# Gathering two experts' tokens at once: single-pass gathers in a two-layer transformer trunk

## The chip, the cores and the metric

The kernel runs on one core of one Trainium2 chip. The metric is the device time of one execution in microseconds. Engines are named as in the profile: PE is TensorE's matmuls and PEld its weight loads, DVE is VectorE, ACT is ScalarE, POOL is GpSimd, SP issues the big transfers. TensorE's clock is granted at one of two levels, 1.2 or 2.4 GHz; the profile gives the share of 2.4.

## The reference

256 tokens of width 1024 in float32 run through two layers, each a mixer of tokens and a mixer of channels with a norm ahead of each, and a final norm. Layer 0 has dilated window attention and a dense SwiGLU of inner width 3584. Layer 1 has stick-breaking attention and eight SwiGLU experts of the same width, of which each token takes two:

```python
def swiglu(hn, w_gate_up, w_down):
    g, u = jnp.split(hn @ w_gate_up, 2, axis=-1)
    return (jax.nn.silu(g) * u) @ w_down

def moe_swiglu(hn, w_router, w_gate_up, w_down):
    logits = jnp.einsum('bsd,de->bse', hn, w_router, preferred_element_type=jnp.float32)
    top_val, top_idx = lax.top_k(logits, TOP_K)
    top_w = jax.nn.softmax(top_val, axis=-1)
    gates = jnp.sum(jax.nn.one_hot(top_idx, N_EXPERTS, dtype=jnp.float32) * top_w[..., None], axis=-2)
    y = jnp.zeros_like(hn)
    for e in range(N_EXPERTS):
        y = y + gates[..., e:e + 1].astype(hn.dtype) * swiglu(hn, w_gate_up[e], w_down[e])
    return y
```

## The kernel before, in words

**Split products.** Every float32 product of an activation and a weight is made of three single-pass matmuls on values of type float32r: high times high, low times high, high times low (`three`). All weights stream through the core in slabs of 1 MB. SP loads a slab into one of seven raw slots, ACT copies it to `w_hi` (L478), DVE subtracts to get `w_lo` (L749), each into one of three buffers, and PE consumes it. SP may issue the next load into a slot when DVE has finished with it; ACT may write a `w_hi` buffer when PE has freed it. `ahead` in the programs of ACT and DVE is the handling of one slab.

**Order.** Each engine has its own program, written out in order; they meet only at semaphores. So an engine that waits in one step holds back all that stands behind it in its own program.

**Activations.** `norm` (L777 to L788) writes the normed tokens to `hn` in four pieces. `transpose_x` turns them on PE, 16 transposes of 128x128, ACT and DVE split the result into `x_hi` and `x_lo`. Ahead of the dense SwiGLU and of the router and experts, the rows of the weights are loaded four neighbours to a partition (long pieces for the DMA), so the transposes take every fourth column of `hn` (`adjacent_tile`, a step of 16 bytes).

**Experts.** The router gives every token a slot number in each of its two experts. An expert is one item: up to 128 tokens. (Were an expert to have more, the loop would run eight further items; here it runs eight.) For an item, DVE makes `pick`, a 0/1 matrix of tokens by slots (L1015), and `gather` multiplies `hn` by it on PE: for each of eight tiles of 128 features and each of two tiles of tokens one float32 matmul, weight operand 128x128 of `hn`, 128 moving columns of `pick`. The result in banks 6 and 7 is split by ACT and DVE into `g_hi` and `g_lo` (L667, L1024). The item then runs 14 chunks of gate and up (two slabs of 12 matmuls with 512 moving columns each), with SiLU, product, transposes (L1500) and splits of the hidden values between them; then seven groups of the down projection (two slabs each). Each row of the result is scaled by its gate, split to `out_hi` and `out_lo`, and scattered back into `h` during the first chunks of the next item. The gather of the next item stands in PE's program behind group 1 of the down projection; on DVE the picks stand behind group 0. The first gather stands ahead of the loop, behind the router. The gather in the last item is made too, and not used.

The loop is a hardware loop over items on PE, ACT and DVE (L1492, L674, L1057). SP loops over the experts' slabs. The line of every matmul in the profile is L1131, that of the helper.

Of the kernel before, what the change touches and what calls it, by code (L numbers as in the profile page):

```python
# [20 lines left out]
NE = 8  # L21
# [20 lines left out]


def adjacent_tile(k):

    return slice((k // SK) * SK * P + k % SK, (k // SK + 1) * SK * P, SK)
# [50 lines left out]
def trunk(nc, x, mix_norm, ffn_norm, dil_w_in, dil_w_out, sb_w_qkv, sb_w_out, ffn_w_gate_up, ffn_w_down,  # L97
          moe_w_router, moe_w_gate_up, moe_w_down, final_norm, out):
    ctx = ExitStack()
    with ctx:  # L100
# [12 lines left out]
        h = place("h", [P, TT, D])  # L113
        hn = place("hn", [P, TT, D])
# [59 lines left out]
        g_hi = place("g_hi", [P, KT, P], F32R)  # L174
        g_lo = place("g_lo", [P, KT, P], F32R)
# [4 lines left out]
        pick = place("pick", [P, TT, P])  # L180
# [10 lines left out]
        slot_of = place("slot_of", [P, TT, 2 * NE + 1])  # L191
# [4 lines left out]
        turns_i = place("turns_i", [P, 1], I32)  # L196
        ends.append(at[0])
# [4 lines left out]
        def sem(name):  # L202
# [55 lines left out]
        s_routed = sem("routed")  # L258
        s_clear = sem("cleared")
# [19 lines left out]
        ITEM = {s_hi: FFN_SLABS, s_split: FFN_SLABS, s_free: FFN_SLABS, s_pick: 1, s_xg: 2, s_ghi: 2, s_glo: 2,  # L279
                s_msilu: GU_CHUNKS, s_mread: GU_CHUNKS, s_mT: GU_CHUNKS, s_mhi: GU_CHUNKS,  # L280
                s_mlo: GU_CHUNKS, s_outhi: 2, s_outlo[0]: 1, s_outlo[1]: 1,
                s_gate: 1, s_putT: 1, s_put: 1, s_scat: 4, s_added: 4}
# [183 lines left out]
        def _(act):  # L466
# [190 lines left out]
            nc.scalar.activation(lgT[:, :], bank[4][0:2 * NE, 0:T], ACT.Copy).then_inc(s_lgTread, 1)  # L657
            act.wait_ge(s_diff, 1)
# [4 lines left out]
            def tokens_hi():  # L663
                for b in range(2):
                    c[s_xg].step()
                    act.wait_ge(s_xg, c[s_xg].now())
                    nc.scalar.activation(  # L667
                        g_hi[:, 4 * b:4 * b + 4].rearrange("p k s -> p (k s)"), bank[6 + b][:, :],
                        ACT.Copy).then_inc(s_ghi, c[s_ghi].step())

            tokens_hi()
            act.wait_ge(s_routed, 1)
            turns = act.value_load(turns_i[0:1, 0:1], min_val=NE, max_val=2 * NE)
            with act.Fori(0, turns) as item:  # L674
                c.enter(ITEM, item)
                done.enter(item, FFN_SLABS)
                for f in filled:
                    f.enter(item, 16 * FFN_SLABS // RAW)
# [37 lines left out]
                for kg in range(DOWN_GROUPS):  # L716
                    ahead()
                    if kg == DOWN_GROUPS - 1:
                        keep_y(0)
                    ahead()  # L720
                    if kg == 0:
                        hidden_hi(GU_CHUNKS - 1)
                    if kg == 1:
                        tokens_hi()
                    if kg == DOWN_GROUPS - 1:
                        keep_y(1)
                c.leave(ITEM, turns, {s_hi, s_free, s_mread, s_msilu, s_mT, s_mhi, s_putT, s_put, s_xg,
                                      s_ghi, s_outhi})
                done.leave(turns)
                for f in filled:  # L730
                    f.leave(turns)
# [8 lines left out]
        def _(dve):  # L740
# [36 lines left out]
            def norm():  # L777
# [5 lines left out]
                for half in range(2):  # L783
                    cols = slice(half * SN, (half + 1) * SN)
                    for t in range(TT):
                        nc.vector.scalar_tensor_tensor(out=hn[:, t, cols], in0=h[:, t, cols],  # L786
                                                       scalar=rstd[:, t:t + 1], in1=gains[:, cols],
                                                       op0=ALU.mult, op1=ALU.mult).then_inc(s_hn, 1)  # L788
# [106 lines left out]
            norm()  # L895
# [66 lines left out]
            norm()  # L962
# [56 lines left out]
            def tokens_lo():  # L1019
                for b in range(2):  # L1020
                    k = slice(4 * b, 4 * b + 4)
                    c[s_ghi].step()
                    dve.wait_ge(s_ghi, c[s_ghi].now())
                    nc.vector.tensor_tensor(  # L1024
                        g_lo[:, k].rearrange("p k s -> p (k s)"), bank[6 + b][:, :],
                        g_hi[:, k].rearrange("p k s -> p (k s)").bitcast(F32),
                        ALU.subtract).then_inc(s_glo, c[s_glo].step())
# [13 lines left out]
            nc.vector.tensor_scalar(turns_i[:, :], turns_f[:, :], float(NE), None, ALU.add).then_inc(s_routed, 1)  # L1041
            tokens_lo()
# [11 lines left out]
            turns = dve.value_load(turns_i[0:1, 0:1], min_val=NE, max_val=2 * NE)  # L1054


            with dve.Fori(0, turns) as item:  # L1057
                c.enter(ITEM, item)
# [18 lines left out]
                for j in range(GU_CHUNKS):  # L1077
# [9 lines left out]
                    if j == 3:  # L1087
                        dve.wait_ge(s_putT, c[s_putT].now())
                        for t in range(TT):
                            ins = nc.vector.tensor_scalar(gate_now[:, t:t + 1], ones[:, 0:1],  # L1090
                                                          gate_of[:, t, bass.ds(item, 1)], None, ALU.mult)
# [12 lines left out]
                for kg in range(DOWN_GROUPS):  # L1104
# [8 lines left out]
                    if kg == 0:  # L1113
                        dve.wait_ge(s_putT, c[s_putT].now())
                        pick_tokens(item + 1)
                        c[s_xg].step(2)
                    if kg == 1:
                        tokens_lo()
                c.leave(ITEM, turns, {s_hi, s_split, s_pick, s_xg, s_ghi, s_glo, s_msilu, s_mT, s_mread, s_mhi, s_mlo,
# [6 lines left out]
        def _(pe):  # L1126
# [99 lines left out]
            def transpose_x(cols):  # L1226
                for half in range(2):
                    for t in range(TT):
                        c[s_hn].step()
                        pe.wait_ge(s_hn, c[s_hn].now())  # L1230
                        for k in range(half * SK, (half + 1) * SK):
                            ins = nc.tensor.transpose(bank[k // 2][:, (k % 2) * T + t * P:(k % 2) * T + (t + 1) * P],  # L1232
                                                      hn[:, t, cols(k)], ident[:, :])
# [6 lines left out]
            transpose_x(plain_tile)  # L1240
# [104 lines left out]
            transpose_x(adjacent_tile)  # L1345
# [21 lines left out]
            transpose_x(plain_tile)  # L1367
# [73 lines left out]
            transpose_x(adjacent_tile)  # L1441
# [47 lines left out]
            gather()  # L1489
            pe.wait_ge(s_routed, 1)  # L1490
            turns = pe.value_load(turns_i[0:1, 0:1], min_val=NE, max_val=2 * NE)
            with pe.Fori(0, turns) as item:  # L1492
                c.enter(ITEM, item)
# [11 lines left out]
                c[s_glo].step(2)  # L1505
                pe.wait_ge(s_glo, c[s_glo].now())
                for j in range(GU_CHUNKS):

                    for kh in range(2):
                        b = next_slab()  # L1510
                        for kl in range(SK):
                            k = kh * SK + kl
                            ins = three(bank[j % 2][:, :], (g_hi[:, k], g_lo[:, k]), (w_hi[:, b, kl], w_lo[:, b, kl]),
# [8 lines left out]
                    if j == 4:  # L1522
# [3 lines left out]
                        for t in range(TT):  # L1526
                            nc.tensor.transpose(bank[6][:, t * P:(t + 1) * P], pick[:, t], ident[:, :])
                        for t in range(TT):
                            ins = matmul(bank[6][:, T:T + 1], pick[:, t], gate_now[:, t:t + 1], start=t == 0,
                                         stop=t == TT - 1)  # L1530
                        ins.then_inc(s_putT, c[s_putT].step())
                for kg in range(DOWN_GROUPS):
# [15 lines left out]
                    if kg == 1:  # L1548
                        c[s_put].step()
                        pe.wait_ge(s_put, c[s_put].now())  # L1550
                        gather()
# [26 lines left out]
```

## Time and profile before

| | us |
|---|---|
| median of 3 runs | 1823.48 |
| lowest and highest | 1820.96, 1824.2 |
| span of the profiled execution | 1822.9 |
| PE busy | 1767.5 |
| PEld busy | 1524.4 |
| DVE busy | 1268.7 |
| ACT busy | 1070.3 |
| POOL busy | 48.1 |

The page has no time for the profiled execution apart from its span, which lies within the three measured times. Its mean granted clock is 0.987. The dense stages take the first 750 us, the router some 30, the eight experts the stretch from about 777 to 1806, and the final scatter and norm the rest.

In the profile a matmul's duration is longer than the distance to the next one, since they overlap; the distance between starts is what counts. An fp32 matmul stands as two records. Where a row of the timeline has xN, its second number is the time from the first start to the last end.

### The profile page before, as it was taken

To read this page: it belongs to the slowest core of one execution; us is meant where nothing else is said; L and a number is where in the kernel's file an instruction comes from. 1 tells how busy PE (TensorE), PEld (TensorE's weight loads), DVE (VectorE), ACT (ScalarE), POOL (GpSimd) and SP (SyncE) were. 2 spreads that over 40 slices of the span, in tenths; PEclk is the share of its full clock that TensorE was granted. 3 is DMA by queue.
4 is the path that set the end of the run, shared out by engine and by line. 5 is a ranking of instruction groups with operands and counts; after the bars stand their busy time and mean duration, and the time that the engine had idled before them with its cause. 6 is when DMAs were issued, how large, how long until landed. Compare 5 with 4: busy or idle time off the path is not lost.

```text
span 1822.9 us, 25803 instructions
## 1 busy us (share of the span) xinstructions
PE 1767.5 (97%) x9766; PEld 1524.4 (84%) x9766; DVE 1268.7 (70%) x1096; ACT 1070.3 (59%) x1037; POOL 48.1 (3%) x87
## 2 busy tenths in 40 slices
PE   7999999899999899799999999999999999999997
PEld 7999998799988887578888888888888888888885
DVE  5444454544444544579799798897997997997987
ACT  4444444444433455367677676776776776776765
POOL 1000000011100011100000000000000000000000
PEclk9999999999999999899999999999999999999998
DMA  9534332265555432279999999999999999999992
GB/s 333 175 116 139 116 116 93 74 215 185 185 179 191 150 116 93 82 250 365 305 348 371 310 348 375 307 348 333 349 354 328 348 361 321 348 368 314 348 375 77
DMA packets 384397, 460.73 MB, mean 253 GB/s; under 512 B 7104, under 2 KB 314304, under 8 KB 384336
## 3 DMA queue, kind: packets, MB, share of 16 engines
q1 hardware_dynamic: 383584, 457.21, 75.9%
q0 software_dynamic: 752, 2.65, 0.4%
q8 instruction: 45, 0.74, 0.2%
q14 instruction: 16, 0.13, 0.0%
HBM read 458.78 MB, written 1.05 MB: 252 GB/s over the span
## 4 chain that ended last, share of the span: by engine, by line
PE 95%; DVE 2%; ACT 1%; issue 1%; DMA 0%; DVEq 0%; SPq 0%; ACTq 0%
PE bank L1131 92%; PE bank L1500 1%; PE bank L1267 1%; PE bank L1232 1%; ACT w_hi L478 1%; DMA raw<-in_dil_w_in 0%; DVE w_lo L749 0%; ACT hn L485 0%; DVE newton L770 0%; DVE a_s L851 0%; DVE hn L786 0%; DVE nmax L856 0%; ACT a_s L536 0%; ACT a_pT L546 0%; DVE mean L763 0%
## 5 line engine op out<-in xcount | busy, mean ns | idle before, releaser
L749 DVE TENSOR_TENSOR w_lo<-raw,w_hi 128x2048 fp32r<-128x2048 f32 x436 | 998.3, 2292 | 317.6 <-ACT w_hi L478 302.4
L478 ACT ACTIVATE w_hi<-raw 128x2048 fp32r<-128x2048 f32 x436 | 835.4, 1916 | 214.8 <-PE bank L1131 210.8
L1131 PE MATMUL bank<-w_hi,g_hi 128*128 128x512 f32 x896 | 357.9, 399 | 1.5 <-DVE g_lo L1024 1.5
L1131 PE MATMUL bank<-w_lo,g_hi 128*128 128x512 f32 x896 | 353.0, 394 | 0.0
L1131 PE MATMUL bank<-w_hi,g_lo 128*128 128x512 f32 x896 | 352.0, 393 | 0.0
L1131 PE MATMUL bank<-x_hi,w_hi 128*128 128x256 f32 x960 | 275.7, 287 | 1.5 <-DVE x_lo L795 1.5
L1131 PE MATMUL bank<-x_hi,w_lo 128*128 128x256 f32 x960 | 273.0, 284 | 0.0
L1131 PE MATMUL bank<-x_lo,w_hi 128*128 128x256 f32 x960 | 272.8, 284 | 0.0
L1131 PEld LDWEIGHTS bank<-w_lo,g_hi 128*128 128x128 f32 x896 | 169.0, 189 | 36.3
L1131 PEld LDWEIGHTS bank<-w_hi,g_hi 128*128 128x128 f32 x896 | 169.0, 189 | 35.8 <-issue 1.7
L1131 PEld LDWEIGHTS bank<-w_hi,g_lo 128*128 128x128 f32 x896 | 169.3, 189 | 34.7
L1131 PEld LDWEIGHTS bank<-x_hi,w_hi 128*128 128x128 f32 x960 | 185.9, 194 | 3.7 <-DVE w_lo L749 1.9
L1131 PEld LDWEIGHTS bank<-x_hi,w_lo 128*128 128x128 f32 x960 | 185.7, 193 | 0.0
L1131 PEld LDWEIGHTS bank<-x_lo,w_hi 128*128 128x128 f32 x960 | 185.7, 193 | 0.0
L1131 PE MATMUL bank<-w_hi,m_hi 128*128 128x512 f32 x448 | 177.2, 396 | 0.0
L1131 PE MATMUL bank<-w_hi,m_lo 128*128 128x512 f32 x448 | 176.3, 393 | 0.0
L1131 PE MATMUL bank<-w_lo,m_hi 128*128 128x512 f32 x448 | 174.7, 390 | 0.0
L1131 PEld LDWEIGHTS bank<-w_hi,m_hi 128*128 128x128 f32 x448 | 84.3, 188 | 18.4
L1131 PEld LDWEIGHTS bank<-w_lo,m_hi 128*128 128x128 f32 x448 | 84.1, 188 | 18.3
L684 ACT ACTIVATE m_sg<-bank 128x256 f32<-128x256 f32 x112 | 43.1, 385 | 94.5 <-PE bank L1131 94.5
L1131 PEld LDWEIGHTS bank<-w_hi,m_lo 128*128 128x128 f32 x448 | 84.3, 188 | 16.6
L1131 PE MATMUL bank<-w_hi,x_hi 128*128 128x256 f32 (+1 forms) x272 | 80.4, 296 | 0.0
(180 smaller groups left out, 1755.7 us busy)
## 6 DMA issues: line engine op xcount, KB each, us to landing
raw<-in_moe_w_gate_up SPq DMA_DIRECT2D x224, 1024.0 KB, 7.5
raw<-in_moe_w_down SPq DMA_DIRECT2D x112, 1024.0 KB, 7.4
raw<-in_dil_w_in SPq DMA_DIRECT2D x36, 1024.0 KB, 5.1
raw<-in_ffn_w_gate_up SPq DMA_DIRECT2D x28, 1024.0 KB, 5.4
raw<-in_ffn_w_down SPq DMA_DIRECT2D x14, 1024.0 KB, 5.2
raw<-in_sb_w_qkv SPq DMA_DIRECT2D x12, 1024.0 KB, 5.1
raw<-in_dil_w_out SPq DMA_DIRECT2D x4, 1024.0 KB, 5.1
raw<-in_sb_w_out SPq DMA_DIRECT2D x4, 1024.0 KB, 5.1
```

Of the source, the lines that this page charges most:

```text
L478: nc.scalar.activation(w_hi[:, b], raw[:, a], ACT.Copy).then_inc(s_hi, c[s_hi].step())
L684: nc.scalar.activation(m_sg[:, j % 2], bank[j % 2][:, 0:256], ACT.Silu).then_inc(s_msilu, c[s_msilu].step())
L749: nc.vector.tensor_tensor(w_lo[:, b], raw[:, a], w_hi[:, b].bitcast(F32), ALU.subtract).then_inc(s_split, c[s_split].step())
L1131: return nc.tensor.matmul(*a, **k)
L1232: ins = nc.tensor.transpose(bank[k // 2][:, (k % 2) * T + t * P:(k % 2) * T + (t + 1) * P], hn[:, t, cols(k)], ident[:, :])
L1267: ins = nc.tensor.transpose(bank[5][:, a * P:(a + 1) * P], a_s[:, n % 2, g, a * P:(a + 1) * P], ident[:, :])
L1500: ins = nc.tensor.transpose(bank[2 + j % 2][:, a * P:(a + 1) * P], m_h[:, j % 2, a * P:(a + 1) * P], ident[:, :])
```

## The change

The expert loop runs over pairs of items. One gather serves a pair. `pick` is 256 slots wide and of type float32r, the tokens are split once, ahead of the loop, into `t_hi` (ACT) and `t_lo` (DVE, in place of `hn`), and a gather is, for each feature tile and token tile, one single-pass matmul with `t_hi` and one with `t_lo`, 256 moving columns each. It is done in two halves of four feature tiles, behind groups 1 and 3 of the second item's down projection, since a bank holds only two tiles of 256 columns; the second half waits until the first is read (`s_glo`). The results go to `x_hi` and `x_lo`, which nothing else uses by then. The norm writes `hn` in tile order for the two stages with neighbouring rows (strided reads of `h` and `gains`, plain write), and all transposes are plain.

```diff
-def adjacent_tile(k):
-    return slice((k // SK) * SK * P + k % SK, (k // SK + 1) * SK * P, SK)
...
+        t_hi = place("t_hi", [P, TT, D], F32R)
+        t_lo = place("t_lo", [P, TT, D], F32R, offset=hn_at)
...
-        pick = place("pick", [P, TT, P])
+        pick = place("pick", [P, TT, 2 * P], F32R)
...
+            nc.scalar.activation(t_hi[:, :, :], hn[:, :, :], ACT.Copy).then_inc(s_thi, 1)
             act.wait_ge(s_diff, 1)
...
-                    if kg == 1:
-                        tokens_hi()
+                    if odd and kg in (1, 3):
+                        tokens_hi(kg // 2)
...
+                        normed, plain, gain = hn[:, t, cols], h[:, t, cols], gains[:, cols]
+                        if adjacent:
+                            normed = normed.rearrange("q (k p) -> q k p", k=SK)
+                            plain = plain.rearrange("q (p k) -> q k p", k=SK)
+                            gain = gain.rearrange("q (p k) -> q k p", k=SK)
+                        nc.vector.scalar_tensor_tensor(out=normed, in0=plain, scalar=rstd[:, t:t + 1], in1=gain,
                                                        op0=ALU.mult, op1=ALU.mult).then_inc(s_hn, 1)
...
-            def pick_tokens(item):
+            def pick_tokens(pair):
                 dve.wait_ge(s_xg, c[s_xg].now())
-                for t in range(TT):
-                    ins = nc.vector.tensor_scalar(pick[:, t], slot_no[:, :], slot_of[:, t, bass.ds(item, 1)], None,
-                                                  ALU.is_equal)
+                for e in range(2):
+                    for t in range(TT):
+                        ins = nc.vector.tensor_scalar(pick[:, t, e * P:(e + 1) * P], slot_no[:, :],
+                                                      slot_of[:, t, bass.ds(2 * pair + e, 1)], None, ALU.is_equal)
                 ins.then_inc(s_pick, c[s_pick].step())
...
             pick_tokens(0)
+            dve.wait_ge(s_thi, 1)
+            nc.vector.tensor_tensor(t_lo[:, :, :], hn[:, :, :], t_hi[:, :, :].bitcast(F32),
+                                    ALU.subtract).then_inc(s_tlo, 1)
...
-                    if kg == 0:
+                    if odd and kg == 0:
                         dve.wait_ge(s_putT, c[s_putT].now())
-                        pick_tokens(item + 1)
-                        c[s_xg].step(2)
-                    if kg == 1:
-                        tokens_lo()
+                        pick_tokens(pair + 1)
+                        c[s_xg].step(4)
+                    if odd and kg in (1, 3):
+                        tokens_lo(kg // 2)
...
-            def gather():
-                c[s_pick].step()
-                pe.wait_ge(s_pick, c[s_pick].now())
+            def gather(kh):
+                if kh == 0:
+                    c[s_pick].step()
+                    pe.wait_ge(s_pick, c[s_pick].now())
+                else:
+                    pe.wait_ge(s_glo, c[s_glo].now())
                 for b in range(2):
-                    for kk in range(4):
-                        k = 4 * b + kk
+                    for kk in range(2):
+                        k = 4 * kh + 2 * b + kk
                         for t in range(TT):
-                            ins = matmul(bank[6 + b][:, kk * P:(kk + 1) * P], hn[:, t, adjacent_tile(k)], pick[:, t],
-                                         start=t == 0, stop=t == TT - 1)
+                            for part, tokens in enumerate((t_hi, t_lo)):
+                                ins = matmul(bank[6 + b][:, kk * T:(kk + 1) * T], tokens[:, t, plain_tile(k)],
+                                             pick[:, t], start=t == 0 and part == 0,
+                                             stop=t == TT - 1 and part == 1)
                     ins.then_inc(s_xg, c[s_xg].step())
+                c[s_glo].step(2)
...
+                own = slice(odd * P, (odd + 1) * P)
+                if not odd:
+                    pe.wait_ge(s_glo, c[s_glo].now())
...
-                            ins = three(bank[j % 2][:, :], (g_hi[:, k], g_lo[:, k]), (w_hi[:, b, kl], w_lo[:, b, kl]),
+                            ins = three(bank[j % 2][:, :], (x_hi[:, k, own], x_lo[:, k, own]), (w_hi[:, b, kl], w_lo[:, b, kl]),
...
-                        gather()
+                    if odd and kg in (1, 3):
+                        gather(kg // 2)
...
+            with pe.Fori(0, pairs) as pair:
+                c.enter(PAIR, pair)
+                for odd in range(2):
+                    item(odd)
```

## Rows read from the trace of the kernel before

**Rows 1.** The page: PE's busy time; the chain's share by line.

```profile
PE 1767.5 (97%) x9766; PEld 1524.4 (84%) x9766; DVE 1268.7 (70%) x1096; ACT 1070.3 (59%) x1037; POOL 48.1 (3%) x87
...
PE bank L1131 92%; PE bank L1500 1%; PE bank L1267 1%; PE bank L1232 1%; ACT w_hi L478 1%; DMA raw<-in_dil_w_in 0%; DVE w_lo L749 0%; ACT hn L485 0%; DVE newton L770 0%; DVE a_s L851 0%; DVE hn L786 0%; DVE nmax L856 0%; ACT a_s L536 0%; ACT a_pT L546 0%; DVE mean L763 0%
```

**Rows 2.** Stretch of one item: length, busy PE, PEld, DVE, ACT, POOL; clock, DMA, GB/s.

```profile
997.00:1125.50 128.50, 128.50 (x580) 106.69 (x580) 111.01 (x83) 90.92 (x76) 0.00 (x0) 1.00 1.04 343
```

**Rows 3.** Chain in order of time (start, us, what): same place of two items.

```profile
868.66 51.32 PE bank L1131 x224
...
997.10 51.32 PE bank L1131 x224
```

**Rows 4.** Timeline of PE (start, us, engine, line): a gather and what follows.

```profile
874.00 7.50 PE L1131 MATMUL bank<-pick,hn 128*128 128x128 f32 x32
881.26 0.48 PE L1131 MATMUL bank<-w_hi,m_hi 128*128 128x512 f32 x1
```

**Rows 5.** Chain in order of time: stretches of 256-column single-pass matmuls.

```profile
15.56 60.20 PE bank L1131 x484
...
358.39 162.18 PE bank L1131 x1344
```

**Rows 6.** Timeline of DVE around the gather of rows 4.

```profile
870.92 2.29 DVE L749 TENSOR_TENSOR w_lo<-raw,w_hi 128x2048 fp32r<-128x2048 f32 x1 [0.22 <-ACT w_hi L478]
...
883.98 4.58 DVE L749 TENSOR_TENSOR w_lo<-raw,w_hi 128x2048 fp32r<-128x2048 f32 x2 [1.11 <-ACT w_hi L478]
```

**Rows 7.** Timeline of all engines ahead of the expert loop.

```profile
765.64 0.20 ACT L659 ACTIVATE r_e<-r_d 128x2 f32<-128x2 f32 x1 [3.53 <-DVE r_d L999]
...
767.70 0.48 DVE L1015 TENSOR_SCALAR pick<-slot_no,slot_of 128x128 f32<-128x128 f32 x2
...
768.24 7.73 PE L1131 MATMUL bank<-pick,hn 128*128 128x128 f32 x32 [1.15 <-DVE pick L1015]
...
776.63 0.69 DVE L1024 TENSOR_TENSOR g_lo<-bank,g_hi 128x512 fp32r<-128x512 f32 x1 [2.94 <-ACT g_hi L667]
...
777.46 0.79 PE L1131 MATMUL bank<-w_hi,g_hi 128*128 128x512 f32 x1 [1.49 <-DVE g_lo L1024]
```

**Rows 8.** Groups by shape: busy us, mean ns; idle before, releaser.

```profile
L749 DVE TENSOR_TENSOR w_lo<-raw,w_hi 128x2048 fp32r<-128x2048 f32 x436 | 998.3, 2292 | 317.6 <-ACT w_hi L478 302.4 <-POOL dist L422 2.8
...
L1131 PEld LDWEIGHTS bank<-pick,hn 128*128 128x128 f32 x288 | 67.9, 328 | 1.6 <-DVE pick L1015 1.2
```

**Rows 9.** Stretch table, columns as in rows 2: the gather ahead of the loop; the loop's start.

```profile
770.00:772.00 2.00, 2.00 (x11) 2.00 (x10) 0.00 (x0) 0.00 (x0) 0.00 (x0) 0.50 0.00 0
...
778.00:780.00 2.00, 2.00 (x6) 1.56 (x5) 0.77 (x5) 0.93 (x1) 0.00 (x0) 0.50 0.00 0
```

**Rows 10.** Timeline of PE: 256-column matmuls soon after an idle time.

```profile
358.83 0.41 PE L1131 MATMUL bank<-x_hi,w_hi 128*128 128x256 f32 x1
359.05 0.41 PE L1131 MATMUL bank<-x_lo,w_hi 128*128 128x256 f32 x1
```

**Rows 11.** Timeline, norm and transposes: plain ones (604.33), then every fourth column.

```profile
604.33 3.65 PE L1232 MATMUL bank<-ident,hn 128*128 128x128 f32 x16 [5.17 <-DVE hn L786]
...
754.93 2.74 DVE L786 SCALAR_TENSOR_TENSOR hn<-h,rstd,gains 128x512 f32<-128x512 f32 x4
...
755.83 3.66 PE L1232 MATMUL bank<-ident,hn 128*128 128x128 f32 x16 [7.85 <-DVE hn L786]
```

**Rows 12.** DMA of gate-up slabs (895 to 965 us), then down slabs (978 to 1006).

```profile
DMA packets 24169, 24.37 MB, mean 348 GB/s; under 512 B 368, under 2 KB 24169, under 8 KB 24169
...
DMA packets 5452, 10.83 MB, mean 387 GB/s; under 512 B 162, under 2 KB 162, under 8 KB 5452
```

**Rows 13.** DMA of 780 to 870 us, first item: the code queue's line.

```profile
q8 instruction: 4, 0.07, 0.3%
```

**Rows 14.** DMA of 1382 to 1510 us: its only queue; issue to landing.

```profile
q1 hardware_dynamic: 36431, 43.88, 103.8%
...
raw<-in_moe_w_gate_up SPq DMA_DIRECT2D x28, 1024.0 KB, 7.6
```

More of the change, by code:

```diff
@@ L660, in _, with tokens_hi, item @@
             nc.scalar.preload_act_table_set("silu_and_others")
-            def tokens_hi():
+            def tokens_hi(kh):
                 for b in range(2):
+                    k = slice(4 * kh + 2 * b, 4 * kh + 2 * b + 2)
                     c[s_xg].step()
                     act.wait_ge(s_xg, c[s_xg].now())
-                    nc.scalar.activation(
-                        g_hi[:, 4 * b:4 * b + 4].rearrange("p k s -> p (k s)"), bank[6 + b][:, :],
-                        ACT.Copy).then_inc(s_ghi, c[s_ghi].step())
-            tokens_hi()
+                    nc.scalar.activation(x_hi[:, k].rearrange("p k s -> p (k s)"), bank[6 + b][:, :],
+                                         ACT.Copy).then_inc(s_ghi, c[s_ghi].step())
+            for kh in range(2):
+                tokens_hi(kh)
             act.wait_ge(s_routed, 1)
[L673 to L678, printed above, removed]
+            pairs = act.value_load(pairs_i[0:1, 0:1], min_val=NE // 2, max_val=NE)
+            def item(odd):
                 def silu(j):
@@ L892, in _ @@
             add_chunk(1, (4, 6))
-            norm()
+            norm(adjacent=True)
             x_lo_parts()
@@ L1053, in _, with item @@
             dve.wait_ge(s_routed, 1)
-            turns = dve.value_load(turns_i[0:1, 0:1], min_val=NE, max_val=2 * NE)
-            with dve.Fori(0, turns) as item:
-                c.enter(ITEM, item)
+            pairs = dve.value_load(pairs_i[0:1, 0:1], min_val=NE // 2, max_val=NE)
+            def item(pair, odd):
                 def hidden(j):
@@ L1112, in _ @@
                         hidden_lo(GU_CHUNKS - 1)
[L1113 removed]
+                    if odd and kg == 0:
                         dve.wait_ge(s_putT, c[s_putT].now())
[L1115 to L1119 removed]
+                        pick_tokens(pair + 1)
+                        c[s_xg].step(4)
+                    if odd and kg in (1, 3):
+                        tokens_lo(kg // 2)
+            with dve.Fori(0, pairs) as pair:
+                c.enter(PAIR, pair)
+                for odd in range(2):
+                    item(pair, odd)
+                c.leave(PAIR, pairs, {s_hi, s_split, s_pick, s_xg, s_ghi, s_glo, s_msilu, s_mT, s_mread, s_mhi, s_mlo,
                                       s_scat, s_added, s_putT, s_gate, s_outhi, *s_outlo})
@@ L1487, in scatter, with item @@
                 c[s_added].step(2)
-            gather()
+            pe.wait_ge(s_tlo, 1)
+            for kh in range(2):
+                gather(kh)
             pe.wait_ge(s_routed, 1)
-            turns = pe.value_load(turns_i[0:1, 0:1], min_val=NE, max_val=2 * NE)
-            with pe.Fori(0, turns) as item:
-                c.enter(ITEM, item)
+            pairs = pe.value_load(pairs_i[0:1, 0:1], min_val=NE // 2, max_val=NE)
+            def item(odd):
                 def transpose_hidden(j):
@@ L1550, in _ @@
                         pe.wait_ge(s_put, c[s_put].now())
-                        gather()
+                    if odd and kg in (1, 3):
+                        gather(kg // 2)
                 for y in s_outlo:
                     c[y].step()
-                c.leave(ITEM, turns, {s_split, s_free, s_glo, s_mread, s_mlo, s_mT, s_scat, s_added, s_gate,
+            with pe.Fori(0, pairs) as pair:
+                c.enter(PAIR, pair)
+                for odd in range(2):
+                    item(odd)
+                c.leave(PAIR, pairs, {s_split, s_free, s_glo, s_mread, s_mlo, s_mT, s_scat, s_added, s_gate,
                                       s_putT, s_put, s_pick, s_xg, *s_outlo})
```

73 lines of the change are left out of this document (39 added, 34 removed).

## The prediction, made before the changed kernel was run

> **What bounds the kernel now.** I read the page's busy times first, then the chain, then stretches of the expert loop. PE is busy for 97% of the span and L1131, the line of every matmul, is 92% of the chain that ended last [rows 1]. The idle times beside it on DVE and ACT (318 us before w_lo alone [rows 8]) cost nothing while this holds. The stretch table shows that this is a real bound in the expert loop: over the 128.5 us of one expert PE is busy all the time at full granted clock, while DVE and ACT have 17 and 38 us free [rows 2]. So a microsecond less of PE work in the loop is a microsecond less of time, as long as nothing else takes over. The same row carries the warning: the share of the 16 DMA engines is 1.04, at 343 GB/s. One expert lasts 997.10 - 868.66 = 128.44 us, from the same place of one item to that of the next [rows 3]. The measured median, 1823.48, is 0.6 above the profiled span of 1822.9; I make the sum on the span and add 0.6. About 0.2% (3.6 us) is what a measurement of this kernel can tell from no change.
>
> **The change, part by part.**
>
> *Gathers in the loop, the main term.* Today each of 8 items holds one gather: 16 fp32 matmuls, each recorded twice, so 32 records. PE's timeline shows the block in the middle of the down projection: it starts at 874.00 and the next weight matmul at 881.26, 7.26 us or 0.227 a record [rows 4]. After, a gather comes once in a pair, in two halves (after groups 1 and 3 of the second expert), with 2 x 8 x 2 = 32 single-pass matmuls with 256 moving columns. Such matmuls with a fresh 128-column weight fill earlier stages: 162.18 us for 1344 is 0.1207 each, 60.20 for 484 is 0.1244 [rows 5]. I take the slower: 32 x 0.1244 = 3.98 a pair. The gain is 8 x 7.26 - 4 x 3.98 = 58.1 - 15.9 = 42.2 us. All of it is on the path.
>
> *What PE waits for around a gather.* ACT and DVE must copy the gathered banks (L667, L1024) before they go on splitting weight slabs, and PE has only two slabs ready meanwhile. Today the first slab after the gather is split at 886.27 (half of the 4.58 us from 883.98) [rows 6]; PE, back at 881.26, needs it two slabs later, at 886.76: a slab of 12 matmuls takes 12 x (51.32 - 7.26)/192 = 2.75 us [rows 3, 4]. The margin is 0.5 us. It is counted from the gather's end, the copies keep their sizes (512 columns each), and the first bank's are done before the gather ends, so both halves keep it; between them lie two groups, 11 us, in which the engines catch up and the wait for s_glo is long met. Cost 0; if that cover is gone, at most the block ACT+DVE of one slab, 4.2 us per half gather, which I don't believe. The first expert of a pair has no copies. The two more picks of a pair (0.24 us each) delay a slab's w_lo at 870.92 by under 0.3 us, ahead of a gather that covers it [rows 6]: 0.
>
> *The gather ahead of the loop.* This doesn't get cheaper. Now: picks at 767.70, PE from 768.24 for 7.73 us, then 1.49 us for the copies of the second bank, the last of them at 776.63, loop at 777.46 [rows 7]. New on the path, on DVE behind the picks: two more picks, 0.5 us, and t_lo, a subtract of 128x2048 like w_lo, 2.29 us [rows 7, 8]. Its t_hi, 128x2048 on ACT and no longer than that, fits into the 3.53 us that ACT idles before L659: nothing [rows 7]. So PE starts near 771.0. It is at the lower clock of 1.2 GHz there (granted 0.50 from 770 to 772) [rows 9], where 256-column matmuls start 0.21 us apart [rows 10]; the present gather isn't slowed by that, the new one is: 15 x 0.21 and a last one of 0.41 are 3.6 us a half. Then 1.5 us for copies, the second half with 3.6 (low clock) or 2.2 (full: 15 x 0.124 and the last), and 1.5 again: 781.2 or 779.8. Against 777.46 that is +3.7 or +2.3. I take +3.0. The clock in which the first expert's matmuls then run may be better or worse than now; its first 6 us run at the lower level today (granted 0.50 from 778 to 780) [rows 9], which bounds this at about 3 us either way.
>
> *The norms that write in tile order* (before the dense mixer and before the router). The transposes behind them read plain instead of every fourth column. Both kinds stand in the trace, after the same sort of idle time, with the same time for 16: 3.66 us for every fourth column (from 755.83), 3.65 for plain ones (from 604.33) [rows 11]. So the gain there is 0. In return, DVE reads h and gains with a step of 16 bytes. No row has a DVE operand of that kind. The nearest row is the transposes' own loads with that step, which cost nothing; the other end is twice the time per element. Four chunks of 128x512 take 2.74 us, 0.67 apart, and PE's transposes follow at 0.83 a chunk [rows 11]. At twice the element time (1.2 apart) the last ones end at 754.93 + 4.8 + 0.1 + 0.83 = 760.7 in place of 755.83 + 16 x 0.207 = 759.1, about 1.5 us later in each norm. So 0 to 3.0 for the two; I take the middle, 1.5. The Trainium skill (SBUF — State Buffer, section Door 1: The DMA port swizzle) speaks for the high end: lines of 16 bytes, and a penalty for each access that goes to a new line. By it the sum would be 1.5 us higher than mine; by the transposes' rows, 1.5 lower.
>
> *Not on the path:* fewer loop turns on each engine (PE's matmuls run through the present loop edge with no gap, since its stretch is busy without a break [rows 2]), x_hi and x_lo in place of g_hi and g_lo, pick in another type: 0.
>
> **Sum:** 1822.9 - 42.2 + 3.0 + 1.5 = 1785.2; with 0.6, **1785.8 us**, 2.1% faster.
>
> **What is late next: the DMA.** Saturated, the queue moves 348 GB/s of gate-up slabs and 387 of down slabs [rows 12]. A slab is 1.0486 MB: 3.01 and 2.71 us, for an expert 28 x 3.01 + 14 x 2.71 = 122.2 us. After the change PE needs 2 x 128.44 - 2 x 7.26 + 3.98 = 246.3 us a pair, the DMA 244.4. There are 1.9 us (0.8%) left, against 6 us an expert now (there is a hole in the traffic after each gather). In the expert without a gather (121.2 us) the DMA falls about 1 us behind. The seven slots cover this: a slab lands 7.6 us after its issue [rows 14] and is wanted about 15 us after it (seven slabs of 2.9 us, less the 4.2 of the w_hi and w_lo that freed its slot, and hand-overs). So PE should still not wait.
>
> **Rivals.**
> 1. *The gather stays bound by its weight loads.* Its weight loads take 328 ns each [rows 8], and 32 records take 7.26 us at full clock and 7.73 in the stretch ahead of the loop, where the clock is mostly the lower one, so something other than the array's columns sets the pitch [rows 4, 7, 9]. If that is not the fp32 form but the gather itself, the 32 new matmuls take 7.26 a pair: gain 29.0, 1799.0 us. Against it: rows 5 have a load per matmul at 0.12.
> 2. *The loop's code.* PE's body doubles to some 1128 matmuls and as many loads (2 x 548 + 32). In the first expert the code queue q8 moves 4 packets, 0.07 MB, later, over a whole item, nothing: the present body stays where it is once loaded [rows 13, 14]. A body twice as long may have to be fetched again at each of 3 jumps back. Price: 0 (nothing shows at the present jump) to a transfer's landing behind the slabs, 7.5 us; half of that, 3 x 3.8 = 11.3 us, gives 1797.1. The Trainium skill (Runtime: NRT & Kernel Launch, section Instruction fetch mechanics) holds that a taken branch out of the loaded window stalls for a fetch and gives PE room for 2048 instructions; by it the present body fits, which agrees with the silence of the code queue, and the doubled one doesn't.
> 3. *The DMA becomes the bound.* If it delivers 2% less than those rates, a pair takes 249.3 us in place of 246.3: +12, 1797.8.
> 4. *Slower.* The doubled body is fetched anew every pair and PE stands at every packet of it, not only at the jump: 4 x about 11 packets of 17 KB (twice what the first expert moved, and a little) = 44 stalls. The gain of 37.7 is gone at 0.86 us each, and the kernel measurably slower from 0.94; at 1.3 it is 1843 us. Against it: the straight-line stages fetch all their code beside loaded DMA queues with PE busy.
> 5. *It doesn't do what it says:* the pick matmuls are still carried out in two parts each, as the fp32 ones are, with 64 records a pair at 0.1244. The gain is 16 us less: 1801.7. Against it: rows 5 are of the same type with one record each.
>
> **How the numbers follow.** Forecast 0.62; rival 1 0.10; 2 0.14; 3 0.06; 4 0.06 (0.04 of it slower, 0.02 within 0.2%); 5 0.02. The forecast's own bounds (prologue 0 to +5, norms 0 to +3, gather 15.4 to 16.5) span 1781 to 1790. The range reaches down to 1780 and up past rivals 1, 2 and 3 to 1801. Faster 0.94, same 0.02, slower 0.04.
>
> **What would show it.** Right: groups with 160 single-pass pick matmuls of 256 columns, 0.12 apart in the loop; a pair of about 246.3 us in the chain; PE busy all through it; no hole of 5 us in the DMA row, its latency up to 9 or 10 us; loop start at 780 to 781. Wrong: PE idle on w_lo or on "issue" inside the loop, instruction packets after the first pair, a pitch near 0.23 in the gather, two records for each of its matmuls, or the granted clock falling below 1.00 between 790 and the end, where a matmul would then cost up to twice its time. The DVE norm chunks tell the step's cost: 0.67 apart or 1.2.

## The result and the profile after

| | before | after |
|---|---|---|
| median, us | 1823.45 | 1801.26 |
| lowest and highest | 1820.96, 1824.2 | 1799.53, 1803.14 |
| span of the profiled execution | 1822.9 | 1797.6 |

Each median is of four runs.

The ratio is 0.9881, with a 95% interval from 0.9869 to 0.9893: 1.2% faster, where the forecast was 1785.8 us, or 2.1%. The time is 0.3 us above the upper end of the range. The difference between the spans is 25.3 us; the forecast had 37.7.

The page of the kernel after: busy times, PE in 40 slices of the span, the code queues, and a group of PE's matmuls. Against [rows 1] PE's share has fallen from 97 to 96%, though PE is supposed to be the bound, and two slices of the loop stand at 8 among the nines. Of the group's 15.0 us of idle time, 13.4 are put down to "issue", time in which the engine waited for nothing that the profile shows.

```profile
PE 1723.4 (96%) x9638; PEld 1477.9 (82%) x9638; DVE 1275.5 (71%) x1102; ACT 1073.9 (60%) x1040; POOL 48.2 (3%) x87
...
PE   7999999899999899779999999999899999899997
...
q8 instruction: 86, 1.41, 0.3%
q14 instruction: 49, 0.40, 0.1%
...
L1151 PE MATMUL bank<-w_hi,x_hi 128*128 128x512 f32 (+1 forms) x1168 | 438.9, 376 | 15.0 <-issue 13.4
```

The waits between 870 and 1760 us say where (engine and line, what it waited for; us in total, times, longest). Three times ACT and six times PE stand on "issue", as no engine did in the loop before:

```profile
ACT w_hi L477 <- issue: 17.9, 3, 6.2
PEld bank L1151 <- issue: 16.3, 6, 3.6
...
PE bank L1151 <- issue: 13.4, 6, 3.2
```

The chain of the kernel after in order of time (start, us, what) gives the places. The pieces of 43.88 and 36.79 us begin at the same place of the first and of the second item of a pair, as the 51.32 of [rows 3] did in each item.

```profile
869.91 43.88 PE bank L1151 x192
...
990.62 36.79 PE bank L1151 x176
1027.41 1.83 issue
...
1033.03 1.77 issue
...
1120.93 43.88 PE bank L1151 x192
...
1241.64 36.79 PE bank L1151 x176
1278.43 2.07 issue
```

From first to second item it is 990.62 - 869.91 = 120.71 us, where 121.2 was forecast and 128.44 was the old length. From second to first it is 130.31, then 131.44 and 131.81, and the waits on "issue" stand right behind the last matmul of the pair, at the jump back. The code queues moved more than before, where the page has:

```profile
q8 instruction: 45, 0.74, 0.2%
q14 instruction: 16, 0.13, 0.0%
```

Now it is 86 and 49 packets.

The timelines of PE, ACT and DVE at the first jump back (start, us, engine, line, operation; in brackets the idle time before it and what ended it):

```profile
1027.03 0.39 PE L1151 MATMUL bank<-w_lo,m_hi 128*128 128x512 f32 x1
1029.25 0.49 PE L1151 MATMUL bank<-w_hi,x_hi 128*128 128x512 f32 x1 [1.83 <-issue]
...
1034.80 0.50 PE L1151 MATMUL bank<-w_hi,x_hi 128*128 128x512 f32 x1 [1.77 <-issue]
```

```profile
1027.45 0.69 ACT L711 ACTIVATE out_hi<-bank,slot_gate 128x512 fp32r<-128x512 f32 x1 [0.25 <-PE bank L1151]
1034.06 3.72 ACT L477 ACTIVATE w_hi<-raw 128x2048 fp32r<-128x2048 f32 x2 [5.92 <-issue]
```

```profile
1029.44 0.74 DVE L1115 SCALAR_TENSOR_TENSOR out_lo<-bank,slot_gate,out_hi 128x512 fp32r<-128x512 f32 x1
1036.00 4.50 DVE L755 TENSOR_TENSOR w_lo<-raw,w_hi 128x2048 fp32r<-128x2048 f32 x2 [5.81 <-ACT w_hi L477]
```

PE stands twice, ACT for 5.92 us, and DVE waits for ACT. Between PE's two stops its matmuls start 0.43 apart in place of 0.23, and the stretch table has the clock below full there (0.83), after PE had stood; that is part of the price of a stop. The second stop comes after nine of a slab's twelve matmuls, so PE isn't waiting for a slab there.

```profile
1026.00:1036.00 10.00, 6.40 (x21) 4.32 (x20) 3.82 (x4) 3.83 (x4) 0.00 (x0) 0.83 1.02 327
```

The gather itself did what it should. PE's timeline has a half of it from 995.97, 16 records:

```profile
995.97 0.28 PE L1151 MATMUL bank<-pick,t_hi 128*128 128x256 f32 x1
996.09 0.28 PE L1151 MATMUL bank<-pick,t_lo 128*128 128x256 f32 x1
...
997.86 0.40 PE L1151 MATMUL bank<-w_hi,m_hi 128*128 128x512 f32 x1
```

That is 1.89 us a half, 3.78 a pair, 0.118 a matmul.

### The profile page after: what moved, and what is told of

Read it like the earlier page. It is cut to its first block, busy times and chain, and to the rows that moved or that the text cites. A ratio compares the mean times of both kernels' runs of the same rounds, so it can differ in the third digit from the quotient of the medians.

```text
span 1797.6 us, 25538 instructions
## 1 busy us (share of the span) xinstructions
PE 1723.4 (96%) x9638; PEld 1477.9 (82%) x9638; DVE 1275.5 (71%) x1102; ACT 1073.9 (60%) x1040; POOL 48.2 (3%) x87
## 4 chain that ended last, share of the span: by engine, by line
PE 94%; DVE 3%; ACT 1%; issue 1%; DMA 0%; DVEq 0%; SPq 0%; ACTq 0%
PE bank L1151 91%; PE bank L1529 1%; PE bank L1287 1%; ACT w_hi L477 1%; DMA raw<-in_dil_w_in 0%; DVE hn L799 0%; PE bank L1252 0%; DVE w_lo L755 0%; ACT hn L484 0%; DVE newton L776 0%; DVE a_s L863 0%; DVE nmax L868 0%; ACT a_s L535 0%; DVE x_lo L807 0%; ACT a_pT L545 0%
## 5 line engine op out<-in xcount | busy, mean ns | idle before, releaser
L1151 PE MATMUL bank<-w_hi,x_hi 128*128 128x512 f32 (+1 forms) x1168 | 438.9, 376 | 15.0 <-issue 13.4
L1151 PE MATMUL bank<-w_lo,x_hi 128*128 128x512 f32 (+1 forms) x1168 | 431.4, 369 | 0.0
L1151 PE MATMUL bank<-w_hi,x_lo 128*128 128x512 f32 (+1 forms) x1168 | 430.0, 368 | 0.0
L1151 PEld LDWEIGHTS bank<-w_hi,x_hi 128*128 128x128 f32 x1168 | 221.6, 190 | 53.0 <-issue 19.0
L1151 PEld LDWEIGHTS bank<-w_lo,x_hi 128*128 128x128 f32 x1168 | 221.4, 190 | 36.9
L1151 PEld LDWEIGHTS bank<-w_hi,x_lo 128*128 128x128 f32 x1168 | 221.6, 190 | 33.9
L863 DVE SCALAR_TENSOR_TENSOR a_s<-dist,negslope,bank 128x384 f32<-128x384 f32 x48 | 29.3, 613 | 37.3 <-PE bank L1151 36.9
```

What stands on the lines that cost most here:

```text
L863: nc.vector.scalar_tensor_tensor(out=a_s[:, n % 2, g], in0=dist[:, g], scalar=negslope[:, n:n + 1], in1=bank[2 + m % 2][:, 0:SEEN], op0=AL ...
L1151: return nc.tensor.matmul(*a, **k)
```

## The experiments

Theory: an engine's loop body that has outgrown what it keeps of its code is fetched again at the jump back; that costs 6 to 7 us at each of three jumps. Rivals: the DMA, which lost its hole behind each gather, or the copies around the new gather, hold PE up. A second question was what had made the old gather slow: its type, its columns, or the way its weights are read.

### No jump, or one

all_in_one_body unrolls the four pairs into one body on PE, ACT and DVE; two_pairs_a_body has two pairs in it (U = 2).

```diff
+        U = 4
...
-                for odd in range(2):
+                for odd in [0, 1] * U:
                     item(odd)
```

> The changed kernel with all four pairs (eight experts) in one loop body, so that PE, ACT and DVE make no jump back; the same work in the same order. Theory (the jump back costs, because the doubled body has to be fetched again): the three stalls of 5.8, 7.0 and 7.3 us go, no idle time put down to issue is left in the expert loop, and the time is some 20 us under the changed kernel's 1801, near 1781. Rival (PE, ACT and the DMA are late at every third crossing for another reason, such as the DMA being nearly full): 1799 to 1803, the idle times stay where they are.

> The changed kernel with two pairs in a body, so one jump back in place of three. Theory (a price per jump, whatever the body's length once it is too long to be kept): about 13 us under the changed kernel, 1788, with one stall of 6 to 7 us in the middle of the eight experts. Rival (a price per fetched byte): as long as the changed kernel, 1801.

all_in_one_body took 1779.42 us, ratio 0.9767 (0.975 to 0.9784); two_pairs_a_body 1786.38, ratio 0.9802 (0.9786 to 0.9819). The chain of all_in_one_body, in order of time:

```profile
870.46 43.88 PE bank L1154 x192
...
991.18 47.68 PE bank L1154 x224
...
1115.69 43.88 PE bank L1154 x192
```

From second to first item it is now 124.51 us. Against that the three jumps of the kernel after cost 5.8, 6.9 and 7.3, 20.0 us together, and its median is 21.8 above this one. With two pairs in a body there is one jump left; its chain has 1235.63 and 1367.79 for the two places beside it, 132.16 us, one stall of 7.7. Its time is near the 1788 of a price per jump. A price per fetched byte falls: q8 still moves 80 packets in it. The DMA of all_in_one_body between 870 and 1740 us (queues with packets, MB and share; issues with their median landing):

```profile
DMA packets 257566, 312.83 MB, mean 360 GB/s; under 512 B 4761, under 2 KB 205465, under 8 KB 257515
...
q1 hardware_dynamic: 257515, 312.14, 107.7%
q8 instruction: 33, 0.54, 0.3%
q14 instruction: 18, 0.15, 0.0%
...
raw<-in_moe_w_gate_up SPq DMA_DIRECT2D x196, 1024.0 KB, 10.4
```

The queue is full to the end and a slab takes 10.4 us to land, and still none of PE's waits stands in the list of that stretch. So the DMA isn't the bound, and rival 3 falls. The same rows tell that the amount of code isn't what costs: straight through the four pairs q8 moves 33 packets beside the slabs and nobody stands. Its page has 78 packets of q8 in all, against 86 of the kernel after and 45 of the kernel before. So a loop of pairs fetches at least as much as the same eight items written straight, which fits a body that keeps nothing from one turn to the next; a straight body is fetched ahead without a stall, and only the jump is paid for.

### The doubled body alone, and engine by engine

old_gather_pair_body is the kernel before with two items in each body and nothing else changed; old_pair_body_pe, _act and _dve do this on one engine only.

```diff
             with pe.Fori(0, turns) as item:
-                c.enter(ITEM, item)
+                c.enter(PAIR, item)
+                for n in range(2):
+                    one(2 * item + n)
```

> The kernel before, its fp32 gather in every item, only with two items in a loop body on PE, ACT and DVE. Theory (body length alone is the cause): slower than before by the three stalls, 15 to 20 us, 1839 to 1843. Rival (the new gather or its waits are the cause): 1823, as before.

> The kernel before with two items in the loop body on PE alone; ACT and DVE keep one. Theory A (PE's own code, the longest, is what has to be fetched again): nearly all of the 23 us that the two-item body cost on all three engines, 1840 to 1845. Theory B (the stall starts on ACT, idle for 5.9 us, and reaches PE through late slabs): near 1822.

> The kernel before with two items in the loop body on ACT alone. Theory A (PE's code): 1822, as before, and either no idle time on ACT at the crossing or one that PE's ready slabs cover. Theory B (ACT's code): 1835 or more. In between, 3 us a crossing or some 1830, if ACT alone stands 6 us and two ready slabs of 2.75 us cover all but the end.

> The kernel before with two items in DVE's body alone, PE and ACT with one. If DVE's body of two items stays loaded: no change, 1823 within 0.2%. If it doesn't: stalls at three jumps like those of PE alone or ACT alone (22 us), 1845.

| two items a body on | us | ratio (interval) | the three jumps: item above 128.44 |
|---|---|---|---|
| PE, ACT, DVE | 1844.48 | 1.012 (1.0101 to 1.0139) | 9.0, 7.6, 6.6 |
| PE | 1845.72 | 1.0124 (1.0103 to 1.0144) | 9.0, 7.5, 6.2 |
| ACT | 1845.77 | 1.0126 (1.0109 to 1.0143) | 7.7, 8.5, 7.3 |
| DVE | 1840.24 | 1.0099 (1.0082 to 1.0116) | 6.8, 5.7, 6.5 |

The doubled body makes the old kernel 1.2% slower, with the old gathers and with holes in its DMA traffic: the longer body is enough by itself. And each engine alone is enough. The losses don't add up, as they wouldn't if the fetches lie beside each other. Why one jump costs 9.0 us and another 5.7 was not tried. Of the waits, those of old_pair_body_act (870 to 1800 us), then of old_pair_body_dve (870 to 1840):

```profile
ACT w_hi L481 <- issue: 18.5, 3, 6.2
...
PE bank L1140 <- DVE w_lo L756: 17.1, 3, 5.7
```

```profile
DVE w_lo L752 <- issue: 12.8, 3, 4.3
PE bank L1140 <- DVE w_lo L752: 11.7, 3, 4.0
```

PE, whose own body of one item stays where it is, waits for the engine that fetches. q8 is PE's code (86 packets with the PE body doubled, 45 with ACT's or DVE's), q14 that of ACT and DVE (33 and 32, against 16 before).

The other way round, the changed kernel with four pairs in the body of PE alone, then of PE and ACT, and one pair a body on the others:

```diff
         def _(pe):
+            U = 4
...
         def _(act):
+            U = 1
...
         def _(dve):
+            U = 1
```

> The changed kernel with PE's four pairs in one body (no jump back), ACT and DVE still with one pair a body and three jumps back. Theory (each engine whose body no longer fits fetches again at its own jump, the fetches of all engines lie beside each other, so the slowest alone sets the stall): ACT w_hi still waits some 6 us on issue at each of three jumps, the odd-to-even crossings stay near 131 us against 124.5, time 1797 to 1801. Rival (only PE's code costs time): 1779, crossings 124.5, no issue wait of PE.

> PE and ACT with four pairs in one body, DVE alone with one pair a body. If DVE's body of one pair is short enough to stay loaded: 1779 with crossings of 124.5 us, as with everything in one body. If it is fetched again at each of three jumps: DVE w_lo waits on issue there, crossings near 130 and 1796 to 1801.

one_body_pe_only took 1802.11 us (ratio 0.9884, 0.9867 to 0.99), the same as the kernel after: PE's own stops are gone, and it waits for DVE instead, which waits for ACT. The waits (870 to 1840 us), then the chain at the first jump, where ACT's sequencer (ACTq) stands at its loop line:

```profile
PE bank L1160 <- DVE w_lo L761: 15.5, 3, 5.2
```

```profile
1026.85 6.03 issue
1032.88 0.05 ACTq L730
```

one_body_pe_act took 1796.67 (0.985, 0.9834 to 0.9866). Here DVE alone jumps, and the first alternative of its expectation, that a body of one pair fits there, is refuted. The chain at its last jump:

```profile
1528.07 1.92 ACT w_hi L481
1531.11 1.11 issue
1532.97 4.11 issue
1537.19 2.30 DVE w_lo L761
```

So a cure has to reach all three engines; curing one or two gives back 0 and about 4.6 us of the 22. Even those 4.6 aren't won at the jumps. In the profiled executions the three jumps cost 23.0 us with PE alone cured (items of 132.41, 132.12 and 132.04 us) and 19.7 with PE and ACT cured (131.45, 131.62 and 130.13), against 20.0 with none: DVE's stop by itself costs as much as all three together. Where the 4.6 come from is not shown.

### What made the old gather slow

old_with_tile_norm is the kernel before with the norms in tile order and plain reads by the transposes and the fp32 gather. all_in_one_natural is all_in_one_body with norm, transposes and the reads of t_hi and t_lo as in the kernel before, every fourth column.

```diff
-                            ins = matmul(bank[6 + b][:, kk * P:(kk + 1) * P], hn[:, t, adjacent_tile(k)], pick[:, t],
+                            ins = matmul(bank[6 + b][:, kk * P:(kk + 1) * P], hn[:, t, plain_tile(k)], pick[:, t],
```

> The kernel before with the norm written in tile order, and plain transposes and plain gather loads; all else as before. The norm's four pieces should take 4.30 us in place of 2.74 and cost about 0.9 us at the dense stage and 1.5 at the router. If the step of 16 bytes in the weight loads set the 0.227 us a record of the fp32 gather, each of nine gathers gets shorter, to 0.14 us a record by the shortest fp32 load elsewhere: 20 to 25 us faster in all. If the fp32 form sets it: 2 to 3 us slower than before.

> The changed kernel in one body, with the norm, the transposes and the gather's loads in natural order as before: single-pass gather with weight loads at a step of 16 bytes. Theory (the step makes a weight load slow whatever the type): the gather's matmuls start 0.22 to 0.23 us apart, 3.4 us more in each of four pairs and 2 to 3 more ahead of the loop, less 2.4 us for the norms: 1779.4 + 13.6 + 2.5 - 2.4, near 1793. Rival (only fp32 loads suffer from the step): the gather keeps 0.118 and the norms' 2.4 us are saved, 1777.

old_with_tile_norm took 1790.05 us, ratio 0.9826 (0.9809 to 0.9843): faster than the kernel after, with only the tile-order part of the change. Its fp32 gather in PE's timeline, against [rows 4]:

```profile
870.32 3.73 PE L1135 MATMUL bank<-pick,hn 128*128 128x128 f32 x32
873.80 0.48 PE L1135 MATMUL bank<-w_hi,m_hi 128*128 128x512 f32 x1
```

3.48 us for the 32 records, 0.109 each in place of 0.227. An item takes 124.65 us in place of 128.44. Its weight loads between 780 and 1700 us, in groups (busy us, mean ns), take 192 ns, against 328 of [rows 8]:

```profile
L1135 PEld LDWEIGHTS bank<-pick,hn 128*128 128x128 f32 x224 | 26.1, 192 | 0.6
```

all_in_one_natural took 1793.93, ratio 0.9841 (0.9825 to 0.9858), 14.5 us more than all_in_one_body. Its pairs have 120.72 and 128.01 us, the second 3.5 longer, 14.0 for four. The same groups of it:

```profile
L1158 PE MATMUL bank<-pick,t_lo 128*128 128x256 f32 x48 | 19.1, 398 | 0.0
...
L1158 PEld LDWEIGHTS bank<-pick,t_lo 128*128 128x128 f32 x48 | 15.8, 329 | 0.0
```

A step of 16 bytes in the weight load makes it 328 ns, in either type and with 128 or 256 columns behind it; read plain it is about 190. This holds at a granted clock of 1.00. At 0.50 the plain load is as long as the strided one: the gather of old_with_tile_norm ahead of the loop begins at 0.50 and ends at full clock, and its plain loads between 769.7 and 771.5, then between 773 and 775.2, are

```profile
L1135 PEld LDWEIGHTS bank<-pick,hn 128*128 128x128 f32 x9 | 2.0, 328 | 1.2 <-DVE pick L1019 1.2
```

```profile
L1135 PEld LDWEIGHTS bank<-pick,hn 128*128 128x128 f32 x17 | 2.0, 193 | 0.0
```

So rival 1 had the right culprit, the weight loads, and the change cured it by a part that I had priced as a cost: the tile order.

one_item_single_pass asks what is left for the single-pass type. It adds to old_with_tile_norm the t_hi, t_lo and pick of float32r, still 128 slots and one item a gather.

```diff
-                            ins = matmul(bank[6 + b][:, kk * P:(kk + 1) * P], hn[:, t, plain_tile(k)], pick[:, t],
+                            for part, tokens in enumerate((t_hi, t_lo)):
+                                ins = matmul(bank[6 + b][:, kk * P:(kk + 1) * P], tokens[:, t, plain_tile(k)],
+                                             pick[:, t], start=t == 0 and part == 0,
```

> The kernel before (one item a body) with the norms in tile order and t_hi, t_lo and pick in the single-pass type: 32 matmuls with 128 moving columns an item in place of 16 fp32 ones (two records each). Theory (a fresh weight load each sets the pitch of about 0.109 us once it is read plain): the gather takes 3.5 us an item as with fp32, time 1790 plus about 2 for t_lo ahead of the loop, 1792. Rival A (128 single-pass columns take 0.06 us and the loads hide): 1.9 us an item, 1779. Rival B (single pass is slow below 256 columns): a pitch of 0.2 or more, 7 us an item, about 1820.

It took 1797.88 us, ratio 0.9855 (0.9839 to 0.9872), and an item has the same 124.65 us: single-pass type brings nothing with 128 columns. That a fresh load each sets the 0.11 us is not shown by itself, but columns don't: twice as many take 0.118. Rivals A and B of its expectation fall, and the loss ahead of the loop is larger than I had it, 7.8 us in place of 2: the first weight matmul of the loop starts at 783.38 against 776.59, and there the granted clock is 0.50 until 784 and 0.63 until 790, where old_with_tile_norm has 0.92 from 772 to 778 and 1.00 from then on:

```profile
784.00:790.00 6.00, 6.00 (x19) 4.76 (x18) 2.78 (x4) 2.05 (x2) 0.00 (x0) 0.63 0.05 11
```

What the pair brings, then, is one gather with 256 columns at 0.118 in place of two with 128 at 0.109: the second half of the columns comes almost free.

### The best version

all_in_one_dense_natural is all_in_one_body with the dense stage's norm and transposes as before, where no gather reads `hn`.

```diff
-            norm(adjacent=True)
+            norm()
             x_lo_parts()
             ahead()
```

> The changed kernel in one body, with the norm ahead of the dense stage back in natural order (its transposes take every fourth column again), since nothing but transposes reads it; the router's norm stays in tile order. Expected 0.9 us less than the same without this, 1778.5, if the transposes there cost the same either way; within what can be told.

It took 1778.43 us, ratio 0.9757 (0.9741 to 0.9773), the lowest of all, 2.4% below the kernel before. From all_in_one_body it can't be told apart (1776.66 to 1779.18 against 1778.36 to 1781.22); the expected gain of the norm is about 0.9 us.

## Why the prediction missed

**The failed step** is the one that I put under "Not on the path": "fewer loop turns on each engine (PE's matmuls run through the present loop edge with no gap ...) ... 0". The present edge has no gap because the present body stays loaded; the doubled one doesn't. I had this as rival 2 with a chance of 0.14 and 11.3 us. It happened, and cost 20.0 us: my 3.8 us a jump was the middle between 0 and a landing of 7.5, and the measured 5.8 to 7.3 are near the landing. The row that should have moved the chance is the one I named, [rows 13, 14]: four packets for the first item and then none is a sign that code is kept, and a thing that is kept has a size. I also counted PE alone. ACT's and DVE's bodies doubled as well, and each of them would have cost about as much. The Trainium skill (Runtime: NRT & Kernel Launch, section Instruction fetch mechanics) says that a taken branch out of the loaded window forces a fetch before work goes on. The stops of 5.8 to 7.3 us at the jumps, and none in a straight body with 33 packets, agree with it.

**The gathers in the loop.** New: 3.98 forecast, 3.78 measured, 0.8 us less for four. Old: 7.26 of the block in the timeline, but an item is 128.44 - 120.71 = 7.73 us shorter without it; 8 x 0.47 = 3.8 us more gain. Some of that lies in the block (51.32 - 43.88 = 7.44 in the chain), the rest in the pieces of 24 matmuls between the hidden values, 5.50 us before and 5.48 after; why these differ was not tried. Right in sign and near in size, with the wrong cause and so by luck: I took the low pitch from single-pass rows that also read their weights plain. Single pass with every fourth column is at 0.23 (all_in_one_natural), fp32 read plain at 0.109. "The nearest row is the transposes' own loads with that step, which cost nothing" was the misreading: both kinds of transposes in [rows 11] ran at a granted clock of 0.50 (604.3 to 607.9 and 755.8 to 759.0), with loads of 224 ns on average in either. The rows of old_with_tile_norm say that at this clock the step costs a load nothing, and the gathers in the loop run at 1.00. [rows 8] had the warning: 328 ns, where the other 128x128 loads of matmuls in that view have 188 to 198. The same change happened to make the gather's reads plain, which is why the number held.

**The norms.** Bounds 0 to 3.0, middle 1.5. The timeline of DVE ahead of the router, against the 2.74 of [rows 11], and PE's loads that follow it piece by piece:

```profile
755.60 4.30 DVE L799 SCALAR_TENSOR_TENSOR hn<-h,rstd,gains 128x512 f32<-128x512 f32 x4
756.83 0.72 PEld L1252 LDWEIGHTS bank<-ident,hn 128*128 128x128 f32 x4 [8.62 <-issue]
...
757.83 0.72 PEld L1252 LDWEIGHTS bank<-ident,hn 128*128 128x128 f32 x4 [0.29 <-DVE hn L799]
```

A piece takes about 1.06 us in place of 0.67, and the transposes now wait for each. The picks behind the router start at 769.91 against 767.70 [rows 7], 2.2 us later: about 1.4 of this stands before the small matmuls that rank the tokens, and 0.8 comes in them, which run at a granted clock of 0.50 (767 to 769), against 0.80 before (765.5 to 767.2). The Trainium skill (SBUF — State Buffer, section Door 1: The DMA port swizzle) speaks of a penalty for each access that goes to a new line of 16 bytes. The trace agrees, with 1.6 times the time of a piece on DVE. The weight loads of 328 against 190 ns at full clock would be a larger case of it; that they are alike at 0.50 shows that something slower can cover the step.

**Ahead of the loop.** The loop starts at 781.87 against 777.46, 4.4 us later where 4.5 was forecast (norms and gather together). With 2.2 of it already there at the picks, the gather's part is 2.2 in place of 3.0; two misses cancel. The first expert then ran 3.2 us faster than before, the end of the bound of 3 that I had named and not taken: the granted clock is 1.00 from 778 to 784, where it was 0.50 from 778 to 780 [rows 9].

```profile
778.00:784.00 6.00, 4.28 (x25) 3.74 (x26) 2.66 (x10) 3.11 (x3) 0.00 (x0) 1.00 0.00 0
```

**What PE waits for around a gather, and the DMA** (rival 3): both 0, as forecast. The latency was 10.4 us without the stalls, above the 9 or 10 that I had. Rival 4, a stop at each packet, didn't happen either: 33 packets straight through, no stop. Nor rival 5: a half of the gather has 16 records.

**The sum again**, on the spans: forecast 1785.2; jumps +20.0, new gather -0.8, old gather -3.8, the place of [rows 3] in the first item 1.25 later (869.91 against 868.66) in place of 4.5, -3.25; 1797.35, against 1797.6. The other terms hid 8 us of the one that failed. In decomposition by runs: the tile order alone gives 33.4 us (1823.5 to 1790.05), pairs with single-pass gathers another 10.6 if the code didn't stall (1779.42), and the doubled loop body takes back 21.8. The shares of the first two hang on the order: pairs and single pass first, with strided reads, give 29.6 (all_in_one_natural), and the tile order then 14.5.

## What to carry to other kernels

A loop whose body is kept has a code size that counts as a resource, on each engine by itself: before doubling a body, look whether the code queues fall silent after the first turn, and either stay under that size on all engines or unroll the whole loop, which was fetched ahead here without a stall. Compare the mean time of weight loads between groups before blaming a type; reading every fourth float in them cost more than the two-part fp32 form did. When a row shows no cost for a habit, ask whether something slower covered it there, and at which clock the row was taken.

## What was not expected of the hardware

- A body of one item (548 matmuls and as many loads on PE) loops without any packet of code and without a gap; one of two items is fetched anew each turn, with 6 to 9 us lost at each jump. It holds for PE, ACT and DVE alike, though their bodies differ much in the number of instructions; where between one and two items the edge lies for each wasn't tried.
- The code queue moves 33 packets in 870 us beside a DMA queue at 107.7% without a stop of any engine, as long as no jump is in the way.
- The stalls of three engines at one jump don't add up: 1.2% with all, 1.2% with PE or ACT alone, 1.0% with DVE alone.
- A 128x128 weight load of fp32 at a step of 16 bytes takes 328 ns against 190 at a granted clock of 1.00, and each matmul behind it starts 0.23 us after the last, in place of 0.11 or 0.12. At 0.50 the two loads take the same 328 ns.
